# Down matrices of experts 1 to 30 loaded from ScalarE's DMA queue instead of SyncE's

## Chip, cores and metric

One core of a Trainium2 chip. The metric is the device time of one execution in microseconds; the kernel before has a median of 1084.66 us over 3 runs (1084.65 to 1085.85).

## The reference, cut

One layer of a hybrid encoder on 256 frames and 16 meta tokens of width 1024, all in float32: a mixer (windowed attention beside retention, with input and output projections), then a mixture of experts whose weights are 32 times a gate/up matrix of 1024 x 2048 and a down matrix of 1024 x 1024.

```
h += W_out [ headRMS(attention) || GroupNorm(retention) * silu(gate) ]
h += top-4-of-32 clamped-SwiGLU MoE(RMSNorm(h))
```

A token goes to 4 of the 32 experts, but 256 tokens together use nearly all of them, so the kernel reads every expert: 403 MB of weights.

## The kernel before, in words

The weights pass through `ring`, a buffer in SBUF of ten slots of 2 MB (128 partitions x 4096 floats). An expert is six chunks of one slot: four of gate/up (two of the eight blocks of 128 input features each) and two of down. The chunks come in the order in which TensorE uses them: four gate/up chunks of expert 0 (the head), then for each expert e the four gate/up chunks of expert e+1 and the two down chunks of expert e. In the code j counts the chunks within a group of eight experts (`UNROLL`), u = j // 6 is the expert in the group, and c = j % 6 the chunk, gate/up for c < 4 (`GU`) and down above. The 32 experts are 4 groups. Loops run over rounds (one round for these inputs: the page counts 128 gate/up loads, 32 x 4), over the first three groups, and the last group is written out.

`load_body` (L447) has SyncE (SP) issue all chunks in this order. Each load into a slot waits until TensorE has used the chunk that lay there, ten chunks earlier, by the counter `chunk_used`, which PE raises after each chunk; the load raises `big_full[slot]` when it has landed. The very last down chunk (`load_last`, L417, L421) is loaded in four parts. The issue of gate/up is L415, that of down L425.

TensorE's `expert_step` (L1465) for expert n: gather the tokens of an expert (`gather`, L1403), spread the earlier expert's output back to the tokens (`spread`, L1416), bias (L1382), then gate/up of expert n+1 (L1435). After two of its four chunks it turns the activations of expert n (`transpose_act`, L1447), spreads the second half and turns the selection (L1421). After the fourth it multiplies by the down matrices of expert n (`down`, L1454). `last_step` (L1504) does the downs of expert 31.

ScalarE's `expert_step` (L660) copies the turned activations out of PSUM (`take_actT`, L654), then the turned selection (`take_selT`, L646), does the sigmoid of the next expert (L650), and copies the expert's output (`take_y`, L658), for which it waits on `chunk_used`. VectorE does the rest of the activation (L982 to L989), the selection and the additions to h (L996). In the kernel before ScalarE issues only five small loads, at the start (L542, L544).

Of the kernel before, what the change touches and what calls it, by code (L numbers as in the profile page):

```python
# [27 lines left out]
P = 128  # L28
# [10 lines left out]
E = 32  # L39
# [11 lines left out]
NSLOT = SINGLES // 2  # L51
GU, DOWN = 4, 2
EC = GU + DOWN
UNROLL = 8
GROUPS = E // UNROLL
# [10 lines left out]
PRE = len(IN_CHUNKS) + 4  # L66
# [20 lines left out]
def ring_slot(i):  # L87

    return RING_ORDER[i % NSLOT]
# [7 lines left out]
HEAD = GU  # L97
BODY = UNROLL * EC
HOLE = range(BODY - EC, BODY - EC + GU)
PER_ROUND = E * EC  # L100


def body_slot(j):

    return ring_slot(HEAD + j)


def body_before(j):

    return j - NSLOT if j >= NSLOT else max(m for m in range(BODY) if m % NSLOT == j) - BODY  # L110
# [64 lines left out]
def build(nc, a):  # L175
    ctx = ExitStack()
    with ctx:
# [3 lines left out]
        def sem(name):  # L181
            return ctx.enter_context(nc.semaphore(name))
# [118 lines left out]
        big_full = [sem(f"big_full{d}") for d in range(NSLOT)]  # L301
        chunk_used = sem("chunk_used")
# [53 lines left out]
        def big(d):  # L356
            return ring[:, d * BIG:(d + 1) * BIG]
# [13 lines left out]
        def four(ap):  # L371
            return ap.rearrange("p (a b) -> p a b", a=4)
# [3 lines left out]
        def _(sp):  # L376
            w_in = a["w_in"][0].rearrange("(k p) n -> p k n", p=P)

            def load_in(c):
                g, k, n = IN_CHUNKS[c]  # L380
                _, c0, w, _ = PROJ[g]
                sp.dma_start(slot(pre_slot(c)).rearrange("p (k n) -> p k n", n=w),
                             w_in[:, k:k + n, c0:c0 + w]).then_inc(slot_full[pre_slot(c)], 16)
# [20 lines left out]
            for j in range(4):  # L404
                c = len(IN_CHUNKS) + j
# [6 lines left out]
            dn = a["w_down"][0].rearrange("e (j p i) n -> e j p (i n)", p=P, i=4)  # L412

            def load_gate_up(e, k, d):
                sp.dma_start(big(d), gu[bass.ds(e, 1), k].rearrange("e p n -> (e p) n")).then_inc(big_full[d], 16)  # L415

            def load_last(e, d):  # L417

                rows = dn[bass.ds(e, 1), DOWN - 1].rearrange("e p n -> (e p) n")
                for i in range(4):  # L420
                    sp.dma_start(big(d)[:, i * D:(i + 1) * D], rows[:, i * D:(i + 1) * D]).then_inc(  # L421
                        last_part[i] if i < 3 else big_full[d], 16)

            def load_down(e, c, d):
                sp.dma_start(big(d), dn[bass.ds(e, 1), c].rearrange("e p n -> (e p) n")).then_inc(big_full[d], 16)  # L425

            def wait_mixer(d):

                if d < EARLY // 2:
                    sp.wait_ge(chunk_used, pre_last(d) + 1)  # L430
                elif d < 8:
                    sp.wait_ge(ret_ps, NT)
                    sp.wait_ge(pv_ps, NT)
                else:
                    sp.wait_ge(mix_ready, 2 * NT)
# [11 lines left out]
            def load_body(g, r, head=False, end=False):  # L447

                for j in range(BODY):
                    if end and j in HOLE:  # L450
                        continue
                    u, c = divmod(j, EC)
                    s = body_slot(j)
                    if not head:
                        sp.wait_ge(chunk_used, g * BODY + r * PER_ROUND + (PRE + HEAD + body_before(j) + 1))
                    elif HEAD + j >= NSLOT:
                        sp.wait_ge(chunk_used, r * PER_ROUND + (PRE + HEAD + j - NSLOT + 1))
                    elif isinstance(r, int):
                        wait_mixer(s)
                    if c < GU:  # L460
                        load_gate_up(g * UNROLL + (u + 1), c, s)
                    elif end and j == BODY - 1:
                        load_last(g * UNROLL + u, s)
                    else:
                        load_down(g * UNROLL + u, c - GU, s)

            load_head(0)
            load_body(0, 0, head=True)
            with sp.Fori(1, GROUPS - 1) as g:
                load_body(g, 0)  # L470
            load_body(GROUPS - 1, 0, end=True)
            sp.wait_ge(rounds_ready, 1)
            rounds = sp.value_load(rounds_i[0:1, 0:1], min_val=1, max_val=SEQ // CAP)
# [65 lines left out]
        def _(act):  # L539
# [104 lines left out]
            def take_selT(n):  # L644
                act.wait_ge(selT_ps, n + 1)
                S.copy(selT, bank[5][:, 0:NT * P].rearrange("p (a b) -> p a b", a=NT)).then_inc(selT_sb, 1)  # L646

            def sigmoid(n):
                act.wait_ge(gate_sb, n + 1)
                S.activation(sig, gate, ACT.Sigmoid, scale=ALPHA).then_inc(sig_sb, 1)  # L650

            def take_actT(n, dst):
                act.wait_ge(actT_ps, n + 1)
                S.copy(dst, four(bank[3][:])).then_inc(actT_sb, 1)  # L654

            def take_y(src, used):
                act.wait_ge(chunk_used, used)
                S.copy(y, src[:]).then_inc(y_sb, 1)  # L658

            def expert_step(n, r, used):  # L660

                take_actT(n, actT)
                take_selT(n + r + 1)
                sigmoid(n + 1)
                take_y(bank[2], used)
# [3 lines left out]
            with act.Fori(0, rounds) as r:  # L669
                take_selT(r * (E + 1))  # L670
                sigmoid(r * E)
                with act.Fori(0, GROUPS - 1) as g:
                    for u in range(UNROLL):
                        expert_step(r * E + g * UNROLL + u, r, r * PER_ROUND + g * BODY + (PRE + HEAD + (u + 1) * EC))
                for u in range(UNROLL - 2):
                    e = (GROUPS - 1) * UNROLL + u
                    expert_step(r * E + e, r, r * PER_ROUND + (PRE + HEAD + (e + 1) * EC))
                take_actT(r * E + E - 2, actT)
                take_selT(r * (E + 1) + E - 1)
                sigmoid(r * E + E - 1)  # L680
                take_actT(r * E + E - 1, last_actT)
                take_y(bank[2], r * PER_ROUND + (PRE + PER_ROUND - DOWN))
                take_selT(r * (E + 1) + E)
                take_y(bank[3], r * PER_ROUND + (PRE + PER_ROUND))
# [363 lines left out]
        def _(pe):  # L1048
# [8 lines left out]
            def project(g, beside=None):  # L1057


                _, _, w, left = PROJ[g]  # L1060
                per, q = SLOT // w, w // 4
                first = GROUP_END[g] - chunk[0]
                k0 = 0 if w == 256 or first == 2 else per
                src = slot(0) if g == KV else next_chunk()
                if k0 == 0 and g == VR:
                    pe.wait_ge(proj_sb, KR + 1)
                    pe.wait_ge(score_sb, 2 * HEADS)
                if k0 == 0 and g == GR:
                    pe.wait_ge(proj_sb, QR + 1)
                for kk in range(per):  # L1070
                    k = k0 + kk
                    if beside is not None:
                        beside(k)
                    if g == KV and k % 2 == 0:
                        pe.wait_ge(kv_part[k // 2], 16)
                        pe.wait_ge(xg_gain, k // 2 + 1)
                    rhs = src[:, kk * w:(kk + 1) * w]
                    for t in range(NT):
                        lhs = xT[:, k, tok(t)] if g in (KV, VR) else tok_q(xT[:, k, :], t)
                        ins = T.matmul(bank[(1, 7)[t] if g == VR else 2 * (g % 2) + t][:, 0:w], lhs, rhs, start=(k == 0), stop=(k == KT - 1))  # L1080
                if g == KV:
                    for k in range(KT):
                        ins = project_left(k, src[:, k * w:(k + 1) * w], q)
                chunk[0] += 1
                if g != VR:
                    ins.then_inc(chunk_used, 1)
# [503 lines left out]
```

## Time and profile before

| | |
|---|---|
| median of 3 runs | 1084.66 us |
| the profiled execution | 1085.92 us |
| its span | 1084.1 us |
| mean granted clock of TensorE | 0.993 |
| busy TensorE, VectorE, ScalarE | 94%, 26%, 10% |
| moved by DMA | 425.90 MB, mean 393 GB/s |

The span is what the page divides; the execution's time has 1.8 us around it. The page cuts the span into 40 slices of 27.1 us. "Landing" of a load is the time from its issue to the increment of its semaphore. SPq and ACTq are the places where SyncE and ScalarE issue loads.

### The profile page before, as it was taken

The numbers are of one execution on the slowest core, as the hardware profiler recorded it, in microseconds if no ns is written. First come the engines' busy times: TensorE is split into PE (matmuls) and PEld (weight loads), VectorE is DVE, ScalarE is ACT, GpSimd is POOL, SyncE is SP. The second block draws the span as 40 slices with busy tenths as digits, with TensorE's granted clock in tenths as the row PEclk, the third lists the DMA queues.
The fourth block names the chain that finished last, engine by engine and source line by source line (L and its number), as shares of the span: only waits on it lengthen the run. The fifth ranks groups of instructions, "written<-read, shape, count | busy, mean of one in ns | idle before, by whom it ended". The sixth has DMA issues, their size and how long they took to land.

```text
span 1084.1 us, 12137 instructions
## 1 busy us (share of the span) xinstructions
PE 1016.4 (94%) x4861; PEld 417.8 (39%) x4861; DVE 283.7 (26%) x629; ACT 108.3 (10%) x219; POOL 31.9 (3%) x31
## 2 busy tenths in 40 slices
PE   8999989999999999999998899999999899989987
PEld 5755444333333333333333243333333333323322
DVE  2342443222222222222222122221222222122212
ACT  2031120000000000000000000000000000000000
POOL 0430100000000000000000000000000000000000
PEclk9999999999999999999999999999999999999999
DMA  9942597999999999999999999999999999999994
GB/s 315 362 193 101 218 378 300 425 427 427 428 428 427 427 427 426 428 427 427 429 426 429 427 426 429 427 426 430 427 427 426 429 429 426 428 428 427 429 425 173
DMA packets 38021, 425.90 MB, mean 393 GB/s; under 512 B 3888, under 2 KB 4912, under 8 KB 13296
## 3 DMA queue, kind: packets, MB, share of 16 engines
q1 hardware_dynamic: 36736, 424.07, 93.5%
q10 hardware_dynamic: 1232, 1.05, 0.3%
q8 instruction: 42, 0.69, 0.3%
q14 instruction: 11, 0.09, 0.0%
HBM read 424.06 MB, written 1.05 MB: 392 GB/s over the span
## 4 chain that ended last, share of the span: by engine, by line
PE 55%; DMA 41%; DVE 1%; issue 1%; ACT 0%; POOL 0%; ACTq 0%; SPq 0%; DVEq 0%; POOLq 0%
DMA ring<-in_w_down 32%; PE bank L1435 23%; PE bank L1454 11%; DMA ring<-in_w_gate_up 8%; PE bank L1080 4%; PE bank L1403 4%; PE bank L1416 3%; PE bank L1301 3%; PE bank L1118 2%; PE bank L1382 1%; DMA ring<-in_w_in 1%; PE bank L1447 1%; PE bank L1410 1%; PE bank L1136 0%; PE bank L1421 0%
## 5 line engine op out<-in xcount | busy, mean ns | idle before, releaser
L1435 PE MATMUL bank<-ring,xT 128*64 128x512 f32 x2048 | 454.8, 595 | 1.6 <-DMA ring<-in_w_gate_up 1.4
L1454 PE MATMUL bank<-ring,xT 128*64 128x512 f32 x992 | 223.2, 596 | 40.5 <-DMA ring<-in_w_down 40.5
L1435 PEld LDWEIGHTS bank<-ring,xT 128*64 128x64 f32 x2048 | 142.1, 137 | 271.9 <-issue 250.7
L996 DVE TENSOR_TENSOR h<-h,bank 128x512 f32<-128x512 f32 x128 | 81.9, 682 | 256.4 <-PE bank L1416 256.4
L1454 PEld LDWEIGHTS bank<-ring,xT 128*64 128x64 f32 x992 | 68.9, 137 | 190.8 <-issue 128.0
L950 DVE TENSOR_TENSOR xT<-bank,table 128x512 f32<-128x512 f32 x30 | 20.7, 691 | 219.2 <-PE bank L1403 219.2
L1416 PE MATMUL bank<-area 64*128 64x512 f32 x256 | 72.9, 647 | 0.9 <-ACT area L658 0.9
L982 DVE TENSOR_SCALAR area<-bank 128x512 f32<-128x512 f32 x32 | 22.1, 692 | 195.8 <-PE bank L1435 195.8
L1403 PEld LDWEIGHTS bank<-area,xr 128*128 128x128 f32 x480 | 60.9, 202 | 30.0 <-issue 30.0
L1403 PE MATMUL bank<-area,xr 128*128 128x128 f32 x480 | 66.7, 294 | 5.6 <-issue 5.6
L1080 PE MATMUL bank<-ring,xT 128*128 128x512 f32 (+1 forms) x128 | 54.3, 564 | 2.7 <-DMA ring<-in_w_in 1.6
L654 ACT COPY xT<-bank 128x512 f32<-128x512 f32 x31 | 18.2, 586 | 337.7 <-PE bank L1447 337.7
L650 ACT ACTIVATE area<-area 128x512 f32<-128x512 f32 x32 | 20.2, 630 | 235.3 <-DVE area L982 235.3
L658 ACT COPY area<-bank 128x512 f32<-128x512 f32 x32 | 18.8, 587 | 221.8 <-PE bank L1454 221.8
L1080 PEld LDWEIGHTS bank<-ring,xT 128*128 128x128 f32 x128 | 23.6, 196 | 24.3 <-issue 20.3
L1118 PE MATMUL bank<-xT,ring 128*128 128x272 f32 x128 | 31.1, 393 | 0.0
L1301 PE MATMUL bank<-ring,xT 128*128 128x512 f32 x64 | 28.7, 598 | 2.0 <-DVE xT L830 1.1
L1447 PEld LDWEIGHTS bank<-table,area 128*128 128x128 f32 x128 | 17.8, 208 | 27.8 <-issue 25.1
L1118 PEld LDWEIGHTS bank<-xT,ring 128*128 128x128 f32 x128 | 24.2, 190 | 6.6 <-issue 1.9
L1447 PE MATMUL bank<-table,area 128*128 128x128 f32 x128 | 23.9, 309 | 1.8 <-DMA ring<-in_w_down 1.8
L1416 PEld LDWEIGHTS bank<-area 64*128 64x128 f32 x256 | 19.6, 186 | 10.5 <-issue 3.2
L986 DVE SCALAR_TENSOR_TENSOR area<-area 128x512 f32<-128x512 f32 x32 | 22.2, 692 | 1.1
(184 smaller groups left out, 401.7 us busy)
## 6 DMA issues: line engine op xcount, KB each, us to landing
ring<-in_w_gate_up SPq DMA_DIRECT2D x128, 2048.0 KB, 37.1
ring<-in_w_down SPq DMA_DIRECT2D x63, 2048.0 KB, 39.9
ring<-in_w_in SPq DMA_DIRECT2D x10, 1024.0 KB, 15.4
ring<-in_w_out SPq DMA_DIRECT2D x4, 1024.0 KB, 15.2
ring<-in_w_down SPq DMA_DIRECT2D x4, 512.0 KB, 23.8
ring<-in_mixer_table SPq DMA_DIRECT2D x1, 1136.0 KB, 17.2
xT<-in_xT SPq DMA_DIRECT2D x4, 272.0 KB, 4.2
ring<-in_w_in ACTq DMA_DIRECT2D x4, 256.0 KB, 7.6
```

The costliest lines, as they stand in the source:

```text
L950: V.tensor_tensor(dst, four(bank[4][:]), spread_cols(g_ffn[:, h0:h0 + 4], 4, 2 * CAP), ALU.mult).then_inc(xg_sb, 1)
L982: V.tensor_scalar(gate, bank[0][:], LIMIT, None, ALU.min).then_inc(gate_sb, 1)
L986: V.scalar_tensor_tensor(up, up, 1.0, gate, ALU.add, ALU.mult).then_inc(dv, 1)
L996: V.tensor_tensor(o, o, bank[b + j][:], ALU.add).then_inc(add_sb, 1)
L1080: ins = T.matmul(bank[(1, 7)[t] if g == VR else 2 * (g % 2) + t][:, 0:w], lhs, rhs, start=(k == 0), stop=(k == KT - 1))
L1118: ins = T.matmul(bank[banks[j]][:, 0:KEYS], src[:, kk * 512 + j * P:kk * 512 + (j + 1) * P], xT[:, k, :], start=(k == 0), stop=(k == KT - 1))
L1301: return T.matmul(bank[OUT_BANKS[2 * t + j]][:], xT[:, k, t * P:(t + 1) * P], out_chunk(k)[:, (k % 2) * D + j * 512:(k % 2) * D + (j + 1) ...
L1403: ins = T.matmul(bank[4][:, k * P:(k + 1) * P], xr[:, t, feat(h0 + k)], sel[:, t, :], start=(t == 0), stop=(t == NT - 1))
L1416: ins = T.matmul(bank[b + j][:], selT[r0:r0 + CAP, t, :], y[r0:r0 + CAP, :], start=True, stop=True)
L1435: ins = T.matmul(bank[f][CAP * j:CAP * (j + 1), :], lhs, src[:, c0:c0 + 512], start=False, stop=(k == KT - 1))
L1447: ins = T.transpose(bank[3][:, i * P:(i + 1) * P], up[:, i:512:4], ident)
L1454: ins = T.matmul(o[CAP * j:CAP * (j + 1), :], left[:, i, CAP * c:CAP * (c + 1)], src[:, i * D + j * 512:i * D + (j + 1) * 512], start=(c = ...
```

## The change

SP leaves out every down chunk but those of expert 0 (which fill the ring before it has turned once) and of expert 31. ScalarE's step for expert n now issues both down chunks of expert n+1, on its own DMA queue, right behind `take_actT`, each with the wait for its slot that SP had. Gate/up stays with SP, with its order and waits.

```diff
900.00:930.00 30.00 load_body, on SyncE
                     u, c = divmod(j, EC)
+                    if c >= GU and not (head and HEAD + j < NSLOT) and not (end and u == UNROLL - 1):
+                        continue
                     s = body_slot(j)
900.00:930.00 30.00 on ScalarE
+            dn = a["w_down"][0].rearrange("e (j p i) n -> e j p (i n)", p=P, i=4)
+
+            def load_next_down(g, u, r):
+                g, u = (g + 1, 0) if u == UNROLL - 1 else (g, u + 1)
+                for c in range(DOWN):
+                    j = u * EC + GU + c
+                    d = body_slot(j)
+                    act.wait_ge(chunk_used, g * BODY + r * PER_ROUND + (PRE + HEAD + body_before(j) + 1))
+                    act.dma_start(big(d), dn[bass.ds(g * UNROLL + u, 1), c].rearrange("e p n -> (e p) n")).then_inc(big_full[d], 16)
+
-            def expert_step(n, r, used):
+            def expert_step(n, g, u, r, used):
                 take_actT(n, actT)
+                load_next_down(g, u, r)
                 take_selT(n + r + 1)
                 sigmoid(n + 1)
                 take_y(bank[2], used)
```

The two loops that call `expert_step` pass the group and the expert in it.

## Rows read from the trace of the kernel before

**Rows 1.** The page, the span in 40 slices: DMA share in tenths and GB/s.

```profile
DMA  9942597999999999999999999999999999999994
GB/s 315 362 193 101 218 378 300 425 427 427 428 428 427 427 427 426 428 427 427 429 426 429 427 426 429 427 426 430 427 427 426 429 429 426 428 428 427 429 425 173
```

**Rows 2.** The page, DMA queues: packets, MB, share of 16 engines' span.

```profile
q1 hardware_dynamic: 36736, 424.07, 93.5%
q10 hardware_dynamic: 1232, 1.05, 0.3%
```

**Rows 3.** Stretches: us, busy time of each engine, clock, DMA share, GB/s.

```profile
190.00:220.00 30.00, 30.00 (x150) 11.55 (x146) 6.74 (x13) 2.76 (x5) 0.00 (x0) 1.00 1.00 425
...
900.00:930.00 30.00, 27.62 (x136) 10.25 (x134) 7.59 (x17) 2.17 (x4) 0.00 (x0) 1.00 1.01 427
...
185.00:190.00 5.00, 5.00 (x26) 1.62 (x24) 1.01 (x2) 0.00 (x0) 0.00 (x0) 1.00 1.03 436
```

**Rows 4.** Waits of PE, us in total, times, longest: 190 to 470, then 500 to 1076.

```profile
PE bank L1403 <- issue: 2.7, 1, 2.7
...
PE bank L1454 <- DMA ring<-in_w_down: 40.5, 33, 2.2
```

**Rows 5.** Timeline of PE, mid-stream: the second down of two successive experts.

```profile
912.57 3.65 PE L1454 MATMUL bank<-ring,xT 128*64 128x512 f32 x16 [1.25 <-DMA ring<-in_w_down]
...
941.92 3.65 PE L1454 MATMUL bank<-ring,xT 128*64 128x512 f32 x16 [1.24 <-DMA ring<-in_w_down]
```

**Rows 6.** Timeline at the loop's start, and issue to landing of single loads (167.76, 180.86, 187.99).

```profile
187.99 3.76 SPq L425 DMA_DIRECT2D ring<-in_w_down  x2
...
192.09 0.59 ACT L654 COPY xT<-bank 128x512 f32<-128x512 f32 x1 [9.87 <-PE bank L1447]
...
193.52 0.37 ACT L646 COPY area<-bank 128x256 f32<-128x256 f32 x1 [0.84 <-PE bank L1421]
...
214.54 3.76 SPq L425 DMA_DIRECT2D ring<-in_w_down  x2
...
167.76 0.33 SPq L415 DMA_DIRECT2D ring<-in_w_gate_up  x1
...
DMA to landing us min/median/max: 7.9/7.9/7.9
...
180.86 0.33 SPq L415 DMA_DIRECT2D ring<-in_w_gate_up  x1
...
DMA to landing us min/median/max: 11.8/11.8/11.8
...
DMA to landing us min/median/max: 9.8/9.8/9.8
```

**Rows 7.** Waits of SP's queue, whole span.

```profile
SPq L425 <- PE bank L1435: 311.6, 61, 24.4
```

**Rows 8.** Two sources at the start: issue ns min/median/max, first and last issue; landing.

```profile
L544 ACTq DMA_DIRECT2D ring<-in_w_in x2: 492/492/492, 1.7 to 2.2; - x2
...
DMA to landing us min/median/max: 6.7/7.6/8.4
...
L386 SPq DMA_DIRECT2D xT<-in_xT x1: 432/432/432, 2.1 to 2.1; - x1
...
DMA to landing us min/median/max: 5.6/5.6/5.6
```

**Rows 9.** The end: timeline of PE, and the four parts of the last load.

```profile
1050.55 3.65 PE L1435 MATMUL bank<-ring,xT 128*64 128x512 f32 x16 [0.44 <-DMA ring<-in_w_gate_up]
...
1055.45 3.65 PE L1454 MATMUL bank<-ring,xT 128*64 128x512 f32 x16 [1.24 <-DMA ring<-in_w_down]
...
1060.89 0.74 PE L1447 MATMUL bank<-table,area 128*128 128x128 f32 x4 [1.79 <-DMA ring<-in_w_down]
...
L421 SPq DMA_DIRECT2D ring<-in_w_down x4: 328/430/432, 1044.5 to 1045.8; - x4
...
DMA to landing us min/median/max: 22.5/23.8/24.9
```

More of the change, by code:

```diff
@@ L673, in _ @@
                     for u in range(UNROLL):
-                        expert_step(r * E + g * UNROLL + u, r, r * PER_ROUND + g * BODY + (PRE + HEAD + (u + 1) * EC))
+                        expert_step(r * E + g * UNROLL + u, g, u, r, r * PER_ROUND + g * BODY + (PRE + HEAD + (u + 1) * EC))
                 for u in range(UNROLL - 2):
                     e = (GROUPS - 1) * UNROLL + u
-                    expert_step(r * E + e, r, r * PER_ROUND + (PRE + HEAD + (e + 1) * EC))
+                    expert_step(r * E + e, GROUPS - 1, u, r, r * PER_ROUND + (PRE + HEAD + (e + 1) * EC))
                 take_actT(r * E + E - 2, actT)
```

## The prediction, as put down before the changed kernel ran

> **What bounds the kernel now.** I began with the page's slices. Slice 1 to 5 is the mixer. From slice 8 on (190 us) the 16 DMA engines are busy all the time and move 425 to 430 GB/s until the last slice [rows 1]; only the queue of SP's loads carries the weights, ScalarE's own queue holds 1.05 MB in all, its five small loads at the start [rows 2]. The table by stretches gives the same in detail: DMA share 1.00 to 1.01 at 190 us and at 900 us, but PE is 30.00 of 30 us busy in the first and 27.62 in the last [rows 3]. So there are two phases. In the waits of PE there is no DMA at all from 190 to 470 us, and 40.5 us in 33 waits after 500, nearly all at the down matrices [rows 4]. In the early phase one expert takes PE 26.55 us (the issue of one pair of downs at 187.99, of the next at 214.54 [rows 6]), while its 12 MB take the DMA 29.35 us (912.57 to 941.92, the same chunk one expert later [rows 5]), 4.89 us a chunk of 2 MB. PE lives on the ten chunks that the ring held when the expert loop began, is caught by the DMA after some 500 us, and waits from there. The DMA never pauses, so the end is: the time at which its stream starts, plus bytes over rate, plus what PE has still to do when the last chunks land. Each of the three can move.
>
> The last view was SP's own waits: its down loads wait for gate/up matmuls, 61 times [rows 7], that is, for the ring slot that each needs. Nothing in SP's program is itself slow, so there is no issue time to win.
>
> **The change part by part.**
>
> *Instructions.* 60 loads go from SP to ScalarE: 30 experts by 2. SP loses 60 issues of 0.33 us, for which nobody waited: 0. ScalarE gets them at 0.49 us each (its own issues at the start, 492 ns [rows 8]), about 1.0 us an expert plus the register arithmetic, between the copy of the turned activations and the copy of the turned selection. Behind them stand that selection copy (0.37 us), the sigmoid and the copy of y. At 192.09 the activation copy runs, at 193.52 the selection copy [rows 6]; PE wants the selection only for the next expert's spread, after the rest of the gate/up and both downs, four chunks of some 3.6 us [rows 5] later. Cost 0; without that cover it would be 1 us for each expert. The semaphore that ScalarE now waits for adds nothing: the chunk whose slot it needs is one of the two that PE finished just before turning the activations. SP's queue is not blocked any more by a down's slot, but its next gate/up needs a later chunk anyway: 0.
>
> *The start of the stream.* Formerly the first moved down (expert 1) was issued when the first gate/up chunk of step 0 was used, at 187.99. Now ScalarE must first get through its activation copy, which begins at 192.09 and takes 0.59 [rows 6]: issue at about 192.8, both downs together. The DMA has little to do then: the load issued at 180.86 landed 11.8 us later, at 192.7, and the down of 187.99 landed at 197.8. A load that meets an empty queue lands 7.9 us after issue, as that of 167.76 did [rows 6]. So the first down lands at 192.8 + 7.9 = 200.7, 2.9 us late, and everything behind it is late by that, for the stream is full from there. One expert on, the backlog is 2.8 us longer (29.35 − 26.55), the same lateness of issue falls into it and costs nothing. Bounds: 0, if the queue still covers it, and 4.8 us, the whole lateness of the issue. I take **+2.9**, from the landing rows.
>
> *The order of landing.* This is the larger part. One queue lands chunks in the order in which PE wants them. With two, who goes first? The only rows with both are at the start: SP's last piece of xT and ScalarE's third piece of w_in were issued within 0.1 us of each other, and landed at 2.1 + 5.6 = 7.7 and 2.2 + 8.4 = 10.6 [rows 8]. In one line they would be 256 KB apart, 0.8 us at the 315 GB/s of that slice [rows 1]. The queues are thus served side by side, and the one with the smaller rows (1 KB against 2.2 KB) gets less. Here both have rows of 16 KB, so I take equal shares. The Trainium skill ("DMA: Bandwidth & Descriptors", Queues, rings and completion order) says that each engine goes round-robin between the queues that have work, packet by packet; by that rule the shares would be equal too, and the trace agrees with it.
>
> A pair of downs then overtakes: when ScalarE issues downs 30, SP's queue still has two gate/ups of expert 30 and the four of expert 31 ahead of them in the old order; sharing equally, the downs are in after four chunk times and the gate/ups are later by up to two. In mid-stream it costs nothing, as the bytes are the same, the ring has ten slots and the DMA always has SP's chunks to go on with: PE's waits move from the downs to the gate/ups. At the end it costs. Before, behind the last gate/up of expert 31 four chunks were still to land (downs 30, downs 31), and PE used them as they came. Now downs 30 have been in for long, and only downs 31 follow it. The last piece landed at 1045.8 + 24.9 = 1070.7; the second down 30 landed at 1060.9; so two chunks are 9.8 us, and the last gate/up, which PE began at 1050.55, came 20.2 us before the end of the stream [rows 9]. Now it comes 9.8 us before it: +10.4. In exchange PE waits no more at the two downs 30, 1.24 and 1.79 us: −3.0. The rest of PE's work, some 30 us from there to the end, stands as it is. **+7.4** with bounds 0 (landing in order) and 10.4 (the two waits come back as others, such as a slower clock after a wait).
>
> *Rate.* Nothing in these rows has two deep queues of such loads. The full stretches are at 425 to 430 GB/s; I take no change, with ±0.2% of the stream's 882 us, some ±2 us.
>
> **Sum.** +2.9 + 7.4 = +10.3 us. The profiled execution took 1085.92 us (span 1084.1 and 1.8 around it), and becomes 1096.2. It is 1.26 above the median shown, 1084.66, so the forecast median is **1095.0**, 0.95% up. Its own range is 1091 to 1100.
>
> **Rivals.**
>
> *A, in line.* Both queues are fed through one place and land in the order of issue. Then only the start's +2.9 is left: 1087.6. Against it are the two landings of [rows 8]; for it, that those loads were small and the queue short. 0.12.
>
> *B, two queues carry more (the other side).* If the full stretches rise above 428 GB/s, each 1% gives 8.8 us of the 882 between 188 and 1070. From 433 GB/s, 1.2% up, the change is no longer slower. At 436, the highest of any 5 us stretch that I read [rows 3], it gains 16.2 and gives back 10.3: 1078.8. Against it: the engines' share is already 1.01 with one queue, and the first slice, with two queues, reached 315 GB/s, though of small rows. 0.09 (0.04 faster, 0.05 within the bound below). The Trainium skill (same page, Issuing engines are not separate DMA queues) says that loads started by several engines run on the same 16 DMA engines and save only issue time; the trace agrees in that no issue of SP's is waited for.
>
> *C, two queues carry less, or ScalarE's gets the smaller share.* A loss of 1% gives 1104. With a third for ScalarE the downs would land last instead of first, PE would find late downs as well as late gate/ups, and the end would slip by up to two chunk times more: 1105. Nothing in rows speaks for it with equal rows of 16 KB. 0.09.
>
> *D, it does not do what it says.* The downs would stay on SP or be so late that ScalarE waits for a slot at each; the first is excluded by the diff, the second by the order of use above. 0.02, at 1085.
>
> **How the numbers follow.** Forecast 0.68. The range 1087 to 1100 takes in nearly all of it and A; outside are B's gain, C and D. A measurement of this kernel tells 0.2%, some 2.2 us, from no change: faster 0.04 (B), same 0.09 (B's middle, D, the low end of A), slower 0.87.
>
> **What would show it.** In the profile after: about 126 MB on ScalarE's queue; its first down issued near 192.8 and landed near 200.7; downs landing some 13 and 23 us after issue in mid-stream where gate/ups take 30 to 45; PE's waits at L1435 on w_gate_up, none at L1454; GB/s unchanged; the DMA silent from about 1073; the last gate/up chunk of expert 31 begun near 1064 and PE without a DMA wait from there. Downs landing after 40 us would mean A, slices above 433 B, below 424 C. A last gate/up begun near 1053 would refute the larger term.

## The result, and the profile after

The changed kernel takes 1096.26 us (median of 4 runs, 1094.73 to 1097.67) against 1085.26 us for the kernel before beside it: a ratio of 1.010, 95% interval 1.0083 to 1.0116, or +11.0 us. The forecast was +10.3 (1095.0 us; range 1087 to 1100). The profiled execution took 1097.67 us with a span of 1095.9.

The page, in the order of the groups ahead of the prediction: the slices [rows 1], the queues [rows 2] and the issues. (In the diff of the change the two lines that begin with 900.00:930.00 only mark the place, `load_body` and ScalarE's block; the figures in them mean nothing.)

```profile
DMA  9943587999999999999999999999999999999991
GB/s 308 357 195 135 211 344 307 386 428 428 427 429 426 427 426 428 428 428 428 426 427 429 427 425 429 428 427 426 429 428 428 428 426 428 428 429 426 427 407 73
...
q1 hardware_dynamic: 28096, 298.23, 65.6%
q10 hardware_dynamic: 9872, 126.89, 27.4%
...
ring<-in_w_gate_up SPq DMA_DIRECT2D x128, 2048.0 KB, 40.5
ring<-in_w_down ACTq DMA_DIRECT2D x60, 2048.0 KB, 15.8
ring<-in_w_down SPq DMA_DIRECT2D x3, 2048.0 KB, 10.8
```

The change does what it says: ScalarE's queue now moves 126.89 MB, where it had 1.05, and a down now lands 15.8 us after issue (median) where it took 39.9 from SP. What did not move is the rate, 425 to 429 GB/s in the full slices with two queues as with one. Two slices did: the eighth, where the expert loop begins, has 386 instead of 425, and the last ones end sooner relative to the end of the span, with 73 instead of 173.

TensorE's waits after 500 us [rows 4] have all but kept their sum and changed their place (line, in total, times, longest):

```profile
PE bank L1449 <- DMA ring<-in_w_gate_up: 41.1, 24, 4.9
```

L1449 is the gate/up matmul, L1435 before. Down matmuls (L1468) wait for no DMA any more. Over the whole span these matmuls wait 47.2 us for loads where they waited 41.9, and the first wait of over a microsecond comes at 433 us instead of 528, as an overtaken gate/up lands later than it did. Moving loads to another queue has not rid TensorE of its waits: they were the price of the bytes, not of the queue.

The start of the loop, to be held against [rows 6]. The columns of a stretch are us, busy time of PE, PEld, DVE, ACT, POOL, then clock, DMA share, GB/s. The first stretch is of the kernel before, the two below it of the changed one.

```profile
192.49 0.58 ACT L656 COPY xT<-bank 128x512 f32<-128x512 f32 x1 [9.87 <-PE bank L1461]
192.80 0.98 ACTq L671 DMA_DIRECT2D ring<-in_w_down  x2
```

```profile
190.00:195.00 5.00, 5.00 (x26) 1.89 (x24) 1.28 (x2) 0.96 (x2) 0.00 (x0) 1.00 0.97 406
...
190.00:195.00 5.00, 5.00 (x26) 1.85 (x24) 1.28 (x2) 0.96 (x2) 0.00 (x0) 1.00 0.52 141
195.00:200.00 5.00, 5.00 (x26) 1.72 (x24) 0.00 (x0) 0.00 (x0) 0.00 (x0) 1.00 0.92 393
```

The two loads leave ScalarE one behind the other from 192.80 on, and the first landed 7.7 us after its issue. In the five microseconds from 190 the DMA moved 141 GB/s where a full stretch has 427: for some 3 us it had nothing to do. This gap is called the hole below. (This execution reached its expert loop 0.4 us later than the one before; times below are therefore counted from the loop's first load, at 168.15 here and 167.76 before.)

The end, against [rows 9]:

```profile
1054.81 5.35 PE L1449 MATMUL bank<-ring,xT 128*64 128x512 f32 x16 [2.31 <-DMA ring<-in_w_gate_up]
...
1062.19 7.09 PE L1449 MATMUL bank<-ring,xT 128*64 128x512 f32 x32
1069.11 3.60 PE L1468 MATMUL bank<-ring,xT 128*64 128x512 f32 x16
...
1082.91 5.37 PE L1468 MATMUL bank<-ring,area 128*64 128x512 f32 x24
```

```profile
L421 SPq DMA_DIRECT2D ring<-in_w_down x4: 328/432/432, 1060.2 to 1061.5; - x4
...
DMA to landing us min/median/max: 10.9/12.0/13.1
```

The last wait for a DMA is at the second gate/up chunk of expert 31; from there TensorE runs without a DMA wait to the end. The stream ends at 1061.5 + 13.1 = 1074.6, and the span 21.3 us later. Before it was 1070.7 and 13.4 us. So the 11.4 us that this execution is longer, counted from the loop's first load, split into 3.5 of stream and 7.9 behind it.

### The profile page after: what moved, and what is told of

Its sections match the earlier page's. It is cut to its first block, busy times and chain, and to the rows that moved or that the text cites. A ratio compares the mean times of both kernels' runs of the same rounds, so it can differ in the third digit from the quotient of the medians.

```text
span 1095.9 us, 12199 instructions
## 1 busy us (share of the span) xinstructions
PE 1024.7 (94%) x4861; PEld 419.8 (38%) x4861; DVE 283.6 (26%) x629; ACT 107.9 (10%) x219; POOL 31.9 (3%) x31
## 3 DMA queue, kind: packets, MB, share of 16 engines
q10 hardware_dynamic: 9872, 126.89, 27.4%
HBM read 424.06 MB, written 1.05 MB: 388 GB/s over the span
## 4 chain that ended last, share of the span: by engine, by line
PE 51%; DMA 46%; DVE 1%; SPq 1%; issue 0%; ACT 0%; POOL 0%; DVEq 0%; POOLq 0%; ACTq 0%
DMA ring<-in_w_gate_up 45%; PE bank L1449 21%; PE bank L1468 11%; PE bank L1094 3%; PE bank L1315 3%; PE bank L1430 2%; PE bank L1417 2%; PE bank L1132 2%; DMA ring<-in_w_in 2%; PE bank L1461 1%; PE bank L1424 1%; PE bank L1396 1%; PE bank L1150 0%; PE bank L1435 0%; PE bank L1140 0%
## 5 line engine op out<-in xcount | busy, mean ns | idle before, releaser
L1449 PE MATMUL bank<-ring,xT 128*64 128x512 f32 x2048 | 472.8, 610 | 47.5 <-DMA ring<-in_w_gate_up 47.2
L1449 PEld LDWEIGHTS bank<-ring,xT 128*64 128x64 f32 x2048 | 143.1, 140 | 334.1 <-issue 252.2
L1468 PE MATMUL bank<-ring,xT 128*64 128x512 f32 x992 | 218.6, 592 | 0.0
L1468 PEld LDWEIGHTS bank<-ring,xT 128*64 128x64 f32 x992 | 71.0, 137 | 140.7 <-issue 140.5
L652 ACT ACTIVATE area<-area 128x512 f32<-128x512 f32 x32 | 20.2, 630 | 252.6 <-DVE area L996 252.6
## 6 DMA issues: line engine op xcount, KB each, us to landing
ring<-in_w_down ACTq DMA_DIRECT2D x60, 2048.0 KB, 15.8
ring<-in_w_in SPq DMA_DIRECT2D x10, 1024.0 KB, 15.8
```

Source lines behind the costliest of these rows:

```text
L1449: ins = T.matmul(bank[f][CAP * j:CAP * (j + 1), :], lhs, src[:, c0:c0 + 512], start=False, stop=(k == KT - 1))
L1468: ins = T.matmul(o[CAP * j:CAP * (j + 1), :], left[:, i, CAP * c:CAP * (c + 1)], src[:, i * D + j * 512:i * D + (j + 1) * 512], start=(c = ...
```

## The experiments

Eight kernels ran, five rounds each, in two sets of four on one chip each. The first six move fewer experts' downs, the seventh issues earlier, the eighth changes the rows of the loads. In this table "stream" is the landing of the last part, counted from the loop's first load, and "behind" the time from there to the end of the span, both from each kernel's one profiled execution. The loop's first load comes at 165.7 to 168.2 us in these executions, at 167.76 in the one of the kernel before, so the two columns do not add up to the difference of the times: for e1 they give +5.9, less 2.1 for a loop that began earlier, and its span is 3.8 us longer. The ratio goes over all executions of a kernel and decides.

| kernel | ratio (95%) | stream | behind |
|---|---|---|---|
| before | | 902.9 | 13.4 |
| the change, experts 1 to 30 | 1.0100 (1.0083 to 1.0116) | 906.5 | 21.3 |
| e1, experts 1 to 29 | 1.0042 (1.0029 to 1.0055) | 905.7 | 16.5 |
| e2, experts 2 to 30 | 1.0070 (1.0055 to 1.0085) | 903.6 | 20.4 |
| e3, experts 2 to 29 | 1.0026 (1.0015 to 1.0037) | 903.0 | 16.5 |
| e4, expert 30 | 1.0064 (1.0051 to 1.0077) | 903.2 | 21.0 |
| e5, experts 2 to 28 | 1.0002 (0.9991 to 1.0013) | 905.4 | 13.4 |
| e6, expert 1 | 1.0030 (1.0020 to 1.0041) | 906.3 | 13.6 |
| e7, issued ahead of the copy | 1.0089 (1.0075 to 1.0103) | 904.0 | 22.9 |
| e8, rows of 8 KB | 1.0164 (1.0150 to 1.0178) | 910.9 | 23.0 |

The edit of e1 to e6: a set of experts, asked on both sides, with the first group of ScalarE's loop written out so that expert 1 can be told apart.

```diff
+BY_ACT = {e for e in range(2, 30)}      # e3; the others by their ranges
@@ SyncE, load_body
-                    if c >= GU and not (head and HEAD + j < NSLOT) and not (end and u == UNROLL - 1):
+                    if c >= GU and (u if head else (GROUPS - 1) * UNROLL + u if end else UNROLL) in BY_ACT:
                         continue
@@ ScalarE, expert_step
-                load_next_down(g, u, r)
+                if (n_of + 1 if n_of is not None else UNROLL) in BY_ACT:
+                    load_next_down(g, u, r)
```

**e1.** 

> ScalarE loads the downs of experts 1 to 29, SyncE those of 30. My theory (two terms, start and end): the start term is left, the end term is gone, so +3 to +3.5 us over the kernel before, near 1088.5, and the last gate/up chunk of expert 31 lands about 19.8 us before the end of the stream again. Rival 1 (a loss spread over the stream, of rate or of waits per expert): 29/30 of the whole, +10.6. Rival 2 (the overtaking of expert 29 still leaves TensorE behind at the end): up to 3 us more than my theory, +6 to +7.

Measured +4.1 us by the medians (1089.74 against 1085.63), between the theory's +3 to +3.5 and rival 2's +6 to +7. The spread loss (+10.6) is out. Stream +2.8, behind it +3.1: the start term stands, and of the end term something is left, as rival 2 had it.

**e2.** 

> ScalarE loads the downs of experts 2 to 30, SyncE those of expert 1. My theory: the first moved load now meets a queue 2.8 us longer, so the start term shrinks from 3.5 to between 0 and 1.5 us, and the end term stands: +7.5 to +9. The stream's end is then at most 1.5 us later than before. Rival (spread loss): +10.6. Rival (start term is the whole of it): 0 to +1.5.

+7.1 us, a little under the +7.5 to +9. The stream is back to within 0.7 us, and what lies behind it is 20.4 us. So nearly all of the start term hangs on the downs of expert 1: one expert on, the queue is long enough to cover most of the late issue. A small hole is left, 400 and 416 GB/s in the stretches from 215 and from 220 us, about 0.4 us of the stream.

**e3.** 

> Both ends are left to SyncE, ScalarE loads the downs of experts 2 to 29, 56 of the 60 loads. My theory: 0 to +1.5 us. Rival 1 (spread loss): +10.3. Rival 2 (expert 29 still leaves TensorE behind): +3 to +4.5.

+2.5 us, and not by the stream (+0.1): what is added lies behind the stream's end, +3.1. The theory's 0 to 1.5 fell here, and the spread loss again; rival 2 had the kind right, its +3 to +4.5 a little high. The timeline of PE in e3 and, below it, in the kernel before:

```profile
1001.93 5.21 PE L1453 MATMUL bank<-ring,xT 128*64 128x512 f32 x16 [2.29 <-DMA ring<-in_w_gate_up]
...
988.50 7.09 PE L1435 MATMUL bank<-ring,xT 128*64 128x512 f32 x32
```

The first line is the last gate/up chunk of expert 29 (L1453 is the gate/up matmul in e3), and the last DMA wait of the execution: 83.8 us before the end TensorE stops waiting. It begins 835.7 us after the loop's first load. In the kernel before the same chunk is the second half of the line shown: it landed at 945.6 + 46.2 = 991.8 and began at 988.50 + 3.44 = 991.94, 824.2 us after the loop's first load (16 matmuls stand 3.44 us apart in a row of them, and take 3.65 behind a wait). So it is 11.5 us late: the two downs of expert 28 have gone ahead of it, 9.8 us, and since 994.74 those of expert 29 share the engines with it as well. Its own 16 matmuls take 1.6 us more than the usual 3.65. From there to the end TensorE can make up only what it used to wait: 1.15, 1.23, 1.22, 1.14, 0.15, 0.44, 1.24 and 1.79, 8.4 us, and with each wait some 0.2 us, together 10.0. 11.5 + 1.6 − 10.0 = 3.1, as seen.

But this is not the last chunk that was overtaken. The downs of expert 29 also pass the last gate/up chunk of expert 30. Its issue and landing in e3, then in the kernel before:

```profile
L416 SPq DMA_DIRECT2D ring<-in_w_gate_up x1: 327/327/327, 983.4 to 983.4; - x1
...
DMA to landing us min/median/max: 46.4/46.4/46.4
...
L415 SPq DMA_DIRECT2D ring<-in_w_gate_up x1: 328/328/328, 975.9 to 975.9; - x1
...
DMA to landing us min/median/max: 45.2/45.2/45.2
```

It landed 863.6 us after the loop's first load instead of 853.4, so 10.2 late, and the six waits that are left from there are worth only 7.2 us. This landing alone leaves 3.0 us, whatever the chunk at 1001.93 did: TensorE came to it 0.2 us after it had landed, and the slow matmuls before it cost the end next to nothing. So the reckoning is the prediction's own for its last expert, taken one expert earlier: the lateness of the last overtaken chunk, less the waits that TensorE still has behind it. A chunk that is overtaken by two needs 9.8 us of later waits for that to be forgotten, and an expert has 2.8.

**e4.** 

> ScalarE loads only the two downs of expert 30, two loads of 60. My theory: the end term alone, +7.4 us (7 to 8.5), stream's end unmoved, no other expert changed, the last gate/up landing 9.8 us before the stream's end. Rival (spread loss): +0.4.

+6.2 us from 2 of 60 loads; behind the stream's end +7.6, the stream itself +0.3. The rival (+0.4) is out. The median stays 1 us under the +7.4, which the interval (1.0051 to 1.0077, +5.5 to +8.4) still takes in.

**e5.** 

> ScalarE loads the downs of experts 2 to 28, 54 of the 60. The theory as it stands after e1 to e4: the change costs in three places, the issue of expert 1's downs (+2.8 to 3.5 us of the stream), the overtaking by the downs of expert 30 (the last gate/up lands two chunks nearer the end), and, where those are taken back, TensorE still behind by 3.1 us from expert 29's overtaking. With all three taken back: 0 to +1 us, and the time from the stream's end to the span's end is again 13.4 us. Rival (each overtaking costs a little anywhere in the stream): as e3, +2.5.

No change that can be measured (at most +1.4 us by the interval), and 13.4 us behind the stream as before, with 54 of 60 loads moved. By the reckoning of e3 the last overtaken chunk is now the last gate/up of expert 29, 9.8 us late by the two downs of expert 28, and the 10.0 us of waits behind it cover that; the last gate/up of expert 30 has nobody ahead of it any more and lands 1.4 us late. TensorE waits at gate/up chunks until 974.13 and meets the stream again at the very end, where the kernel before also waited (L1465 turns the activations there):

```profile
974.13 5.35 PE L1453 MATMUL bank<-ring,xT 128*64 128x512 f32 x16 [2.28 <-DMA ring<-in_w_gate_up]
...
1061.90 0.75 PE L1465 MATMUL bank<-table,area 128*128 128x128 f32 x4 [0.48 <-DMA ring<-in_w_down]
...
215.00:225.00 10.00, 10.00 (x48) 3.55 (x46) 1.29 (x2) 0.96 (x2) 0.00 (x0) 1.00 0.97 374
```

The trace says too how narrow this is. The last gate/up of expert 29 landed 11.3 us late and TensorE began it 11.9 us late, of which the 10.0 leave 1.9. That stays hidden because the stream of this one execution is itself 2.5 us longer. Some 1.2 of the 2.5 are a hole at the downs of expert 2, the first that ScalarE issues here: 374 GB/s for 10 us, the third line. The other 1.3 come at the end, where the second down of expert 30 landed 6.3 us behind the first instead of 4.9; why is open.

**e6.** 

> ScalarE loads only the downs of expert 1. Start term alone: DMA nearly silent for some 3 us before the load at about 192, stream's end +2.8 to +3.5 us later counted from the first issue of the loop, time +2.8 to +3.5, TensorE waiting at the downs as before. Rival (the ring's stock absorbs the gap, as TensorE is ahead of nothing there): 0.

+3.2 us, stream +3.4, and the hole is there:

```profile
185.00:190.00 5.00, 5.00 (x26) 1.41 (x20) 0.00 (x0) 0.00 (x0) 0.00 (x0) 1.00 0.89 377
190.00:195.00 5.00, 5.00 (x26) 2.12 (x26) 1.29 (x2) 0.96 (x2) 0.00 (x0) 1.00 0.64 197
195.00:200.00 5.00, 5.00 (x26) 1.60 (x24) 0.67 (x2) 0.00 (x0) 0.00 (x0) 1.00 1.00 429
```

TensorE is fully busy in all three stretches and feels the hole only some 300 us later, when the stream catches it: its first wait for a down is at 500.3 us. The hole lies some 880 us before the end of the stream and still costs its length there.

**e7.** The whole change, but both downs are issued before the copy.

```diff
-            def load_next_down(g, u, r):
+            def load_next_down(g, u, r, c):
...
-                for c in range(DOWN):
+                if True:
@@ expert_step
-                take_actT(n, actT)
-                load_next_down(g, u, r)
+                load_next_down(g, u, r, 0)
+                load_next_down(g, u, r, 1)
+                take_actT(n, actT)
```

> As the change, but ScalarE issues both downs ahead of its copy of the turned activations, as soon as their slots are free. The first is then issued at about 188 as by SyncE. Theory: the start term goes (stream's end within 0.7 us of before), the end term stays: +7 to +8 us against +11 for the change. Rival (start term comes from the second queue itself, not from the late issue): no better than the change, +11.

The first down leaves at 187.24 and the hole is gone (190 to 195; the two stretches below it are near the end):

```profile
187.24 3.78 ACTq L671 DMA_DIRECT2D ring<-in_w_down  x2
191.17 0.58 ACT L656 COPY xT<-bank 128x512 f32<-128x512 f32 x1 [9.87 <-PE bank L1462]
```

```profile
190.00:195.00 5.00, 5.00 (x26) 1.98 (x24) 1.28 (x2) 0.96 (x2) 0.00 (x0) 1.00 0.97 410
1035.00:1041.00 6.00, 5.62 (x14) 1.71 (x16) 0.00 (x0) 0.00 (x0) 0.00 (x0) 0.52 1.01 426
...
1050.00:1056.00 6.00, 6.00 (x32) 1.96 (x30) 1.28 (x2) 0.00 (x0) 0.00 (x0) 1.00 0.72 284
```

So the late issue makes the hole, not the second queue. But the time missed the forecast: +10.3 us by the medians, not +7 to +8, and by the two ratios, 1.0089 and 1.0100, whose intervals overlap, the kernel can't be told from the change. In the profiled executions the stream gained 2.5 us and TensorE lost 1.6 behind it. The stream gained no more because it has a new hole near its end, 284 GB/s from 1050 to 1056: TensorE is so late there that the slots of expert 31's downs come free only when the queue is nearly empty. The first of these loads was issued 5.6 us before the last gate/up landed, in the change 12.1. TensorE's loss is seen in the row of 1035: the waits have gathered into fewer and longer ones (9 after 470 us, the longest 6.1), and after the last of them, of 4.66 us, the granted clock is about half, so that 16 matmuls take 6.29 us instead of 3.65. (Three times TensorE also waited 1.3 us for the copy of the activations, which now stands behind the issues; the last of these is at 858 us, and later waits make it up.)

```profile
1035.38 6.29 PE L1450 MATMUL bank<-ring,xT 128*64 128x512 f32 x16 [4.66 <-DMA ring<-in_w_gate_up]
```

**e8.** The whole change, with each down loaded as two halves of the columns. TensorE waits for both, and the first group of its loop is written out for that. Of ScalarE's part (the index of `dn` is cut to [...]):

```diff
-                    act.dma_start(big(d), dn[...].rearrange("e p n -> (e p) n")).then_inc(big_full[d], 16)
+                    rows = dn[...].rearrange("e p n -> (e p) n")
+                    act.dma_start(big(d)[:, 0:SLOT], rows[:, 0:SLOT]).then_inc(half_full[2 * c + u % 2], 16)
+                    act.dma_start(big(d)[:, SLOT:BIG], rows[:, SLOT:BIG]).then_inc(big_full[d], 16)
```

> As the change, but each down is loaded in two column halves, in rows of 8 KB instead of 16; same bytes, and two more waits of TensorE. If the queues take turns row by row, ScalarE's gets a third instead of half: first downs land about 17 and 30 us after issue in mid-stream instead of 13 and 23, and TensorE meets late downs too; +14 to +21 us at the end. Rival (the queues share by bytes, or in equal time): landings of 13 and 23 us and +11.

+18 us. Of the loads of one expert the third part, issued at 219.6, and the fourth, at 220.1:

```profile
L673 ACTq DMA_DIRECT2D ring<-in_w_down x1: 340/340/340, 219.6 to 219.6; - x1
...
DMA to landing us min/median/max: 24.1/24.1/24.1
...
L674 ACTq DMA_DIRECT2D ring<-in_w_down x1: 339/339/339, 220.1 to 220.1; - x1
...
DMA to landing us min/median/max: 30.9/30.9/30.9
```

They land at 243.7 and 251.0: 1.05 MB in 7.3 us, 144 GB/s, 0.34 of 427. In the changed kernel, with rows of 16 KB, two downs of one expert:

```profile
L671 ACTq DMA_DIRECT2D ring<-in_w_down x1: 339/339/339, 245.8 to 245.8; - x1
...
DMA to landing us min/median/max: 14.0/14.0/14.0
...
L671 ACTq DMA_DIRECT2D ring<-in_w_down x1: 340/340/340, 246.4 to 246.4; - x1
...
DMA to landing us min/median/max: 24.1/24.1/24.1
```

259.8 and 270.5: 2.1 MB in 10.7 us, 196 GB/s, 0.46. Half the row, and the share falls from about a half to a third: the queues take turns row by row, not byte by byte. The packets of the two queues (q1 is SP's, q10 ScalarE's; packets, MB, share) show it directly, in two successive stretches of 0.61 us of the changed kernel, from 259.72, and in 10 us of e8, from 230:

```profile
q1 hardware_dynamic: 14, 0.23, 88.2%
q10 hardware_dynamic: 2, 0.03, 12.6%
...
q10 hardware_dynamic: 14, 0.23, 87.8%
q1 hardware_dynamic: 2, 0.03, 12.6%
...
q1 hardware_dynamic: 191, 2.87, 67.5%
q10 hardware_dynamic: 191, 1.33, 31.7%
```

At 427 GB/s over 16 engines a row of 16 KB takes one of them 0.61 us (an estimate), so in each of the two stretches nearly every engine moved one row, first of SP's queue and then of ScalarE's. In e8 both queues have 191 packets, and ScalarE's moved less than half the bytes. The Trainium skill ("DMA: Bandwidth & Descriptors", Queues, rings and completion order) says that each engine goes round-robin between the queues at packet granularity and drains a whole packet, typically 9 to 17 descriptors, before it switches. The trace agrees on the turns, and its turns are of one row.

The stream is 8.0 us longer than before. The change has 3.5 of them. The rate has most of the rest, as the 800 us from 240 to 1040 show, e8 first, then the change:

```profile
240.00:1040.00 800.00, 744.49 (x3536) 285.71 (x3534) 182.74 (x376) 58.73 (x109) 0.00 (x0) 0.98 1.01 425
240.00:1040.00 800.00, 749.86 (x3580) 282.32 (x3578) 184.41 (x379) 59.30 (x110) 0.00 (x0) 0.98 1.01 427
```

2 of 427 GB/s over 800 us are some 3.7 us.

## Why the prediction came out

*What bounds the kernel:* right. The bytes are untouched in every run and the rate in all but e8 (425 GB/s), and the time follows from the stream's start, its holes, and what is left behind its end.

*Instructions: 0.* Right. ScalarE's issues took 0.34 us at the median, where 0.49 had been allowed for, and nobody waited for its selection copy; e5, with 54 of the 60 moved, has no measurable cost.

*The start: +2.9.* The step held in kind and place: 3.5 us of stream in the change, 3.4 in e6, 2.8 in e1, and 0.1 to 0.7 without expert 1 in e2 to e4. Its "costs nothing" one expert on was a little too good: where expert 2's downs are ScalarE's first, 0.4 us in e2 and e3 and 1.2 in e5 are lost. That issuing ahead of the copy fills the hole, e7 shows in the trace, and not in the time.

*The order of landing: +7.4.* The mechanism held: equal shares (0.46, and turns of one row), and the last gate/up landed at 1015.8 + 48.9 = 1064.7, 9.9 us before the stream's end. The size held (7.9 behind the stream in the change, 7.6 in e4), but in part by luck. In e2 TensorE began the last gate/up on its landing, as foreseen:

```profile
1060.26 3.65 PE L1453 MATMUL bank<-ring,xT 128*64 128x512 f32 x16 [0.45 <-DMA ring<-in_w_gate_up]
```

That is 9.8 us before its stream's end instead of 20.2, with 3.2 us of waits given back (1.24, 1.79 and the 0.2 behind a wait): 7.2, against the 7.0 by which e2 has more behind the stream than the kernel before. In the change the same chunk began at 1065.6, a microsecond after it had landed: TensorE, not the DMA, set that point, being behind from the slow chunk of 1054.81. The slower clock, which the prediction had only as a bound, adds 0.9 there.

One sentence of that step failed: "in mid-stream it costs nothing". For experts 2 to 28 no cost can be measured. With expert 29 added (e3, e1) 3.1 us are left behind the stream, since the last gate/up of expert 30 is then 10.2 us late (in e3) and only 7.2 us of waits are left behind it. In the change itself this lies under expert 30's, which is why the sum was not hurt.

*Rivals.* A (landing in order) is refuted by the downs' landing after 14 and 24 us and by e8; B and C by rates of 425 to 429 GB/s. The case of C in which ScalarE gets a third was made in e8, and it costs +18 us: 7 over the change, where the prediction had priced 10. D is excluded by the queue's 126.89 MB.

## What to carry to other kernels

Where one stream of loads bounds the end, as here, a second queue added no rate; it changed what lands first, row by row, and a load that overtakes makes an earlier-needed one late. That was free as long as TensorE still had, from the overtaken chunk to the end, more waits than the chunk was late. So look at the last few rounds and at the first one, not at the middle. And let a load be issued as soon as its slot is free: behind an unrelated copy it left a hole in the stream where the queue was short.

## What the runs showed that I had not expected

TensorE's clock after a wait. In the kernel before, the waits came mostly in two pieces of 1.1 and 1.2 us an expert and the clock was 0.993 on the mean; with the waits gathered into single ones it was 0.980 in the change and 0.971 in e7. In e3, behind the wait of 2.29 us:

```profile
1001.00:1003.00 2.00, 1.07 (x4) 0.46 (x6) 0.00 (x0) 0.00 (x0) 0.00 (x0) 0.67 0.98 418
1003.00:1005.00 2.00, 2.00 (x8) 0.55 (x6) 0.00 (x0) 0.00 (x0) 0.00 (x0) 0.50 0.98 418
1005.00:1007.00 2.00, 2.00 (x12) 0.59 (x10) 0.00 (x0) 0.00 (x0) 0.00 (x0) 0.98 1.07 451
```

A granted clock of 0.50 is the level of 1.2 GHz. The 16 matmuls behind that wait took 5.21 us, and those behind one of 2.31 us in the change 5.35, instead of 3.65. It doesn't follow every such wait: in e5 a chunk behind 2.28 us ran at 3.65. Over the ten profiled executions, none of the 152 chunks behind a DMA wait of 1 to 2 us was slow (5.0 to 6.6 us for the 16 matmuls), 31 of the 55 behind 2 to 3 us were, and 16 of the 17 behind more than 3 us.

In mid-stream the cost is made up by shorter waits. In the last experts a slow chunk costs what the next late landing does not hide: next to nothing in e3, 0.9 us in the change, and in e7 2.6, where the last gate/up had landed at 1014.5 + 45.7 = 1060.2 and began at 1063.4.
